# The order of VectorE's additions and low parts in the down pass of a streaming encoder step

**Trace summary.** One profiled execution on the slowest core, in us unless ns is written; L12 is line 12 of the kernel. 1 busy time (PEld: TensorE's weight loads), 2 busy tenths in 40 slices (PEclk: granted clock), 3 DMA queues, 4 the chain that ended last, 5 costly groups with the idle time before them and its releaser, 6 DMA issues.

```text
span 1756.8 us, 30094 instructions
## 1 busy us (share of the span) xinstructions
PE 1647.4 (94%) x11889; PEld 1518.1 (86%) x11889; DVE 1011.9 (58%) x1837; ACT 658.8 (38%) x1427; POOL 480.9 (27%) x662
## 2 busy tenths in 40 slices
PE   7999999998898999999899899999999959999997
PEld 7998889876787999988799899999999948777785
DVE  6557655765566335234324776666666566666765
ACT  5124344575445123014303544444444423333333
POOL 3123322112222001100002444545453531322224
PEclk9999999997999999999999999999999979999998
DMA  6322322245556306247332235444544784342222
GB/s 230 106 78 60 112 65 87 79 161 204 208 197 220 138 25 247 101 153 277 110 133 90 102 129 176 153 143 161 175 153 145 263 317 163 113 179 96 84 84 109
DMA packets 132900, 255.88 MB, mean 146 GB/s; under 512 B 10984, under 2 KB 79208, under 8 KB 130696
## 3 DMA queue, kind: packets, MB, share of 16 engines
q1 hardware_dynamic: 95624, 182.36, 29.9%
q0 software_dynamic: 17376, 51.66, 8.6%
q10 hardware_dynamic: 19760, 19.92, 3.5%
HBM read 189.03 MB, written 65.80 MB: 145 GB/s over the span
## 4 chain that ended last, share of the span: by engine, by line
PE 82%; DVE 7%; ACT 3%; issue 3%; DMA 2%; POOL 1%; SPq 1%; DVEq 0%; ACTq 0%; POOLq 0%
PE banks L2685 26%; PE banks L3179 19%; PE banks L3238 15%; PE banks L2729 5%; PE banks L3193 3%; PE banks L3000 2%; PE banks L2878 2%; PE banks L2908 1%; PE banks L2980 1%; PE banks L2948 1%; PE banks L2673 1%; DMA aq<-hid_d 1%; PE banks L2969 1%; DVE da_lo L2569 1%; ACT probs L1573 1%
## 5 line engine op out<-in xcount | busy, mean ns | idle before, releaser
L2685 PE MATMUL banks<-w_hi,xt_both 128*128 128x256 f32 x2448 | 462.9, 286 | 12.5 <-DVE xt_both L1958 5.3
L2685 PEld LDWEIGHTS banks<-w_hi,xt_both 128*128 128x128 f32 x2448 | 385.6, 190 | 20.2 <-issue 7.9
L2685 PE MATMUL banks<-w_lo,xt_both 128*128 128x256 f32 x1224 | 344.2, 281 | 0.0
L3179 PE MATMUL banks<-xp_hi,wp_hi 128*128 128x288 f32 x896 | 265.4, 296 | 3.3 <-DVE wp_lo L2416 3.0
L3179 PE MATMUL banks<-xp_hi,wp_lo 128*128 128x288 f32 x896 | 265.3, 296 | 0.0
L2685 PEld LDWEIGHTS banks<-w_lo,xt_both 128*128 128x128 f32 x1224 | 232.8, 190 | 0.0
L3238 PE MATMUL banks<-dw_hi,da_hi 128*128 128x512 f32 x448 | 178.6, 399 | 24.2 <-DVE yacc L2590 23.8
L3238 PE MATMUL banks<-dw_lo,da_hi 128*128 128x512 f32 x448 | 177.5, 396 | 0.0
L3238 PE MATMUL banks<-dw_hi,da_lo 128*128 128x512 f32 x448 | 177.3, 396 | 0.0
L3179 PEld LDWEIGHTS banks<-xp_hi,wp_hi 128*128 128x128 f32 x896 | 168.5, 188 | 5.2 <-DVE wp_lo L2416 3.2
L3179 PEld LDWEIGHTS banks<-xp_hi,wp_lo 128*128 128x128 f32 x896 | 168.2, 188 | 0.0
(11 more groups left out here) (296 smaller groups left out, 3350.8 us busy)
## 6 DMA issues: line engine op xcount, KB each, us to landing
aq<-hid_d SPq DMA_DIRECT2D x56, 512.0 KB, 3.6
up_raw<-in_w_up SPq DMA_DIRECT2D x16, 1024.0 KB, 6.8
wd_raw<-in_w_down SPq DMA_DIRECT2D x32, 512.0 KB, 4.0
hid_d<-sq POOLq DMA_DIRECT2D x32, 512.0 KB, 3.4
wq<-in_w_down SPq DMA_DIRECT2D x16, 1024.0 KB, 10.1
hid_d<-up_sum POOLq DMA_DIRECT2D x96, 128.0 KB, 2.3
w_raw<-in_w_xkv ACTq DMA_DIRECT2D x8, 1024.0 KB, 7.1
vc_diff<-in_cache_diff_v SPq DMA_DIRECT2D x8, 1024.0 KB, 5.2
```

What stands on the lines that cost most here:

```text
L2685: last = mm(out, xt[:, k, :], w[:, k, :], start=(k == 0 and n == 0), stop=(k == KD - 1 and n == 2))
L3179: last = mm(out, w[r][:, k, :], x[half][r][:, k, :], start=(begin and k == 0 and n == 0), stop=(k == 3 and n == 2), skip_group_check=True)
```

**Starting point.**

| what | number |
|---|---|
| time, median of 3 | 1756.25 us |
| the profiled execution's own time | 1758.58 us |
| its span | 1756.8 us |
| TensorE matmul busy | 1647.4 us (94%) |
| VectorE busy | 1011.9 us (58%) |
| ScalarE busy | 658.8 us (38%) |
| GpSimd busy | 480.9 us (27%) |
| share of TensorE in the chain that ended last | 82% |
| granted TensorE clock, 1427 to 1441 us | 0.61 |
| granted TensorE clock, 1441 to 1452 us | 0.88 |
| granted TensorE clock, 1452 to 1490 us | 1.00 |

**Reference program.**

```python
def sq_relu_mlp(hn, w_up, w_down):
    return jnp.square(jax.nn.relu(hn @ w_up)) @ w_down
...
hp = hp + sq_relu_mlp(rmsnorm(hp, g_mlp[l]), w_up[l], w_down[l])
...
y_prompt = rmsnorm(hp, g_final)
```

**Patch.** In VectorE's program, an odd step z now makes its four additions ahead of the low parts of step z + 3; before, it made them behind these. Even steps, the low parts ahead of the loop and the last step's are as they were.

```diff
             down_lo(2)
             add_sample()
             for z in range(ZS - 4):
+                if z % 2 == 1:
+                    add_products(z)
                 if z + 3 < ZS:
                     down_lo(z + 3)
-                if z % 2 == 1:
-                    add_products(z)
             down_lo(ZS - 1)
```

**After the run.** Change in run time: -1.5%.

| | before | after |
|---|---|---|
| time, median of 4 runs (lowest to highest) | 1756.6 us (1755.12 to 1757.9) | 1729.25 us (1728.59 to 1735.37) |
| ratio, 95% interval | | 0.9852 (0.9829 to 0.9876) |
| span of the profiled execution | 1756.8 us | 1727.0 us |
| first matmul of the down pass | 1394.7 us | 1390.7 us |
| from there to the end | 362.1 us | 336.3 us |

The down pass takes 362.1 - 336.3 = 25.8 us less.

What follows compares the result with a forecast made beforehand. TensorE was taken to bound the down pass, its pace broken by 23.8 us of waits for VectorE's additions. Sum: 1756.25 - 12 - 1.3 - 10.4 + 0.7 = 1733.3 us; predicted 1733.5 us, range 1729 to 1740.

Steps and rivals of the forecast that it cites:

- the long wait: TensorE's longest wait for VectorE's additions, 13.4 us, behind step 3's: about 1.4 us left, 12 us counted as saved.
- the clock: Clock of 0.88 for 11 us after the longest wait should stay up with hardly a wait: worth 1.3 us.
- the three short waits at the ends of the groups: TensorE's other three waits for additions, about 3.5 us each: all 10.4 us go with additions in VectorE's idle time.
- the tail: After step 51, one pair of four short steps must have low parts of steps 54 and 55: about 0.7 us lost.
- The strongest way to slower: Low parts late behind four additions: 1 us lost at each of the loop's 26 odd steps, 1759 us; chance of slower 0.02.

**Why the prediction was right, and where its sum was off.**

The kernel became faster by 27.35 us (1756.6 to 1729.25 us, ratio 0.9852, interval 0.9829 to 0.9876). 1733.5 us had been forecast, with a range of 1729 to 1740 us, so the time lies 0.25 us inside its lower edge. The waits were named rightly; that the sum came this near is in part luck, as two of its terms missed in opposite ways: the long wait with its clock was put 2.9 us too high (13.3 for 10.4 us), and the clock behind the short waits, worth 5.3 us, was not counted.

**The main cause.** TensorE bounds the down pass, and in four places it stood still because VectorE made the additions that free a PSUM bank behind low parts (the rounding remainders of operands) that were needed only three steps later: 23.8 us in all, 3.0 us after the change. With each of the three short ones went a spell of TensorE at half its clock behind it, some 5.3 us together; with the long one, shortened to 3.0 us, none went. With the additions first in steps 3, 5, 7, 13, 27 and 41 alone the kernel took 1727.22 us against 1756.06 us; the other 20 moved steps give nothing that can be measured in the time.

**Right: the three short waits at the ends of the groups, 10.4 us.** All of them went, as forecast, and the reason given for them holds: VectorE's low parts took 2.85 and 3.38 us beside a pair of sums on GpSimd. With the old order kept and those sums held back, the same waits went and the kernel took 1740.66 us; with the old order changed at the group ends alone, 1740.62 us. Either cure does, since the wait needed both. The Trainium skill, "SBUF — State Buffer", section "SBUF: two separate sides", says that a VectorE operation with two SBUF inputs and a GpSimd operation that reads SBUF share one pair of ports, which one of them holds for its whole instruction; the trace agrees, with 3.38 us for such a subtraction beside the sums, ending 1.1 us after them, and 1.22 us without.

**Mis-sized: the long wait, 12 us forecast, 10.4 us measured.** Of the 13.4 us the forecast left 1.4 us, for step 6 waiting for its own low parts. Instead 3.0 us stayed in step 4, which waits for step 3's additions, and step 6 did not wait. The forecast put no price on step 5's low parts, which still stand ahead of these additions: the new order wrote them straight after step 4's, which release a sum on GpSimd, and the second of the two took 3.40 us beside it instead of 1.22. So this wait came with moving step 1's additions from between them. With these left in their old place, and six later steps moved, that low part took 1.22 us, step 4 waited 0.2 us, and step 6 waited 1.0 us for its own, near the forecast's 1.4 us.

**The term that failed most: the clock, 1.3 us forecast, about 5.3 us measured.** The 1.3 us were for half clock behind the longest wait, read from an 11 us stretch. That spell did not go: it cost 1.5 us before, and 1.5 us after behind the 3.0 us that stayed. The whole 5.3 us came from behind the three short waits, where the forecast counted none: matmuls 0.43 us apart for some 3 us, at a granted clock of 0.52 in 1501.5 to 1505 us. A mean over a longer stretch hides this, 0.96 in 1490 to 1535 us. With 14 extra matmuls, their results unused, in each short wait, and nothing else changed, the spells went and the kernel took 1751.97 us instead of 1756.71 us: 4.7 us for three spells, 1.6 us each. The pace that the forecast took for TensorE's own, 0.234 us per matmul over 312 matmuls, had one such spell in it; over 1152 matmuls after the change it is 0.230 us. The two rates of the clock and that they follow TensorE's recent activity are in the Trainium skill, "TensorE: Matmul & The Clock Gate", section "What's actually happening"; the trace agrees, with 0.43 and 0.23 us between matmuls.

**Right: the tail, 0.7 us lost.** TensorE waited 1.0 us for low parts there, against 0.4 us before, and by the starts of its matmuls 0.8 us were lost.

**Not foreseen, and not of the change.** In the two profiled executions the down pass began at 1394.7 us before and 1390.7 us after, though no engine's order differs ahead of it. In five more kernels, also unchanged ahead of it, it began at 1390.7, 1393.6, 1394.9, 1391.1 and 1394.2 us, the third and fourth of them with the old order of VectorE. So the start does not go with VectorE's order, and the 4.0 us are not counted as a gain; they make the two spans differ by more (29.8 us) than the medians (27.35 us). It looks like scatter between executions, but with one profile of each kernel that is not shown.

The strongest way to slower, low parts that come late behind four additions in every group, did not happen: from step 4 to the tail TensorE ran 264.76 us without a break.

**What to carry to other kernels.**

Where an engine that is far from busy holds up the one that sets the time, look at what it does first: work that frees a buffer for the next step belongs ahead of work needed three steps later, above all ahead of work that can itself be kept waiting by a transfer. Moving one such step may only move part of the wait on, as here from 13.4 us in step 4 to 5.2 us in step 8, until the backlog behind the late transfer is in order too. Before moving all of them, look at what comes to stand back to back: here moving step 1 as well made a wait of 3.0 us. And a wait of TensorE can cost more than its length, as those of 3 us and more did here: add the half-clock spell behind it, read from the starts of single matmuls and not from the mean clock of a long stretch.

**What the runs showed of the hardware that was not expected.**

- A wait of 3.5 us was followed by about 1.6 us of loss at half clock, so the price was near one and a half times the wait. Spells came behind the waits of 3.0, 3.5, 5.2, 6.0 and 13 us in these runs; behind one of 1.8 us and shorter ones the matmuls kept 0.23 us.
- VectorE's additions, which take one operand from PSUM, took 0.69 us beside GpSimd's sums as well as without them (at 1482.67 us beside a pair of sums that ran from 1481.66 us for 5.75 us), while subtractions of two SBUF operands took 1.87 to 3.44 us beside one instead of 1.22 (the one of 3.42 us from 1485.08 us ended 1.1 us after that pair of sums did). At the group ends the new order thus also put the operation that the sum does not disturb next to the sum.
